# Feed-forward up-projection: the high weights times high and low tokens in one 512-column matmul

## What was changed

In the chunks 1 to 21 of each up-projection a block has two matmuls: the high weights times high and low tokens side by side (512 columns, one full bank), and the low weights times the high tokens (256 columns), added into the second half of that bank. The high and low tokens are now one tensor, so that one operand can reach both. A chunk takes two banks, of the pairs 0, 6, 2, 4; ScalarE copies the two second halves to SBUF, and VectorE adds them to the first halves in PSUM. The taps then run as before, VectorE's two groups of taps placed at different pieces. The down-projection, which uses banks 0 to 3, waits for the taps of chunk 20. Chunk 0 keeps its old form.

```diff
--- before.py
+++ after.py
@@ -83,7 +83,7 @@
     ("fg_sums", "fg_z0 fg_z fg_one_more fg_step fg_sums fg_cut fg_cq"), ("fg_log", "fg_abs fg_exp fg_log"),
     ("fg_logits", "fg_logits fg_sums_turned"), ("fg_soft", "fg_masked fg_max fg_neg fg_inverse"),
     ("dl_soft", "dl_biased dl_max dl_neg dl_inverse dl_p_first"), ("dl_reach", "dl_iota dl_causal dl_reach"),
-    ("dl_dist", "dl_dist dl_dist_ready"), ("up_taps", "tap taps"), 
+    ("dl_dist", "dl_dist dl_dist_ready"), ("up_taps", "up_sum tap taps"), ("up_act", "up_cross up_read"),
     ("up_gate", "sigmoid gated_unit"),
 ) for name in names.split()}
 
@@ -269,8 +269,8 @@
         self.bft = sb("bft", [48, 1])
         self.wh, self.wl = (nc.alloc_sbuf_tensor_at(n, [128, NPIECE, PIECE], F32R, offset=split_at + 4 * CH * i)
                             for i, n in enumerate(("wh", "wl")))
-        self.xh, self.xl = (nc.alloc_sbuf_tensor_at(n, [128, KD, T], F32R, offset=split_at + 4 * CH * i)
-                            for i, n in ((2, "xh"), (3, "xl")))
+        self.xhl = nc.alloc_sbuf_tensor_at("xhl", [128, 2, KD, T], F32R, offset=split_at + 8 * CH)
+        self.xh, self.xl = (self.xhl[:, i, :, :] for i in range(2))
         self.left = {"qd": [nc.alloc_sbuf_tensor_at(n, [128, KD, T], F32R, offset=ring_at + 4 * CH * i)
                             for n, i in (("qh", 10), ("ql", 11))]}
         self.decay, self.wfh, self.wfl = (nc.alloc_sbuf_tensor_at(n, [128, 384], F32R, offset=f_at + 4 * (13568 + 384 * i))
@@ -530,6 +530,24 @@
                 if k % 4 == 3:
                     t.then_inc(*self.up("w_used", q))
                     yield q
+
+    def tensor_features_wide(self, stage, p, bank):
+
+        pe, PS = self.pe, self.PS
+        for j in range(2):
+            sums = PS[:, bank + j, :].rearrange("p (i t) -> p i t", i=2)
+            for k in range(8):
+                q = p + 2 * j + k // 4
+                a = k % 4 * 128
+                if k % 4 == 0:
+                    pe.wait_ge(self.low_made(q))
+                if j == 0 and k % 2 == 0:
+                    pe.wait_ge(self.at("x_lo", stage, k // 2))
+                h, l = self.weight(q)
+                pe.e.matmul(sums, h[:, a:a + 128], self.xhl[:, :, k, :], start=k == 0, stop=False)
+                t = pe.e.matmul(sums[:, 1, :], l[:, a:a + 128], self.xh[:, k, :], start=False, stop=k == 7)
+                if k % 4 == 3:
+                    t.then_inc(*self.up("w_used", q))
 
     def tensor_columns(self, stage, p, banks):
 
@@ -2682,10 +2700,15 @@
                 [F[:, 7680 + i * 512:8192 + i * 512].rearrange("p (k t) -> p k t", k=2) for i in range(2)])
 
     def ffn_bank(self, n):
-        return 4 + n % 4
+        return (0, 6, 2, 4)[n % 4]
 
     def ffn_sums(self, n):
-        return self.bank2(self.ffn_bank(n)) if n else self.first_chunk("up")
+        b = self.ffn_bank(n)
+        return self.PS[:, b:b + 2, 0:256]
+
+    def ffn_cross(self, n):
+        b, a = self.ffn_bank(n), 8704 + n % 2 * 512
+        return self.PS[:, b:b + 2, 256:512], self.F[:, a:a + 512].rearrange("p (k t) -> p k t", k=2)
 
     def ffn_tensor(self, layer, before):
         pe, at = self.pe, self.at
@@ -2696,10 +2719,11 @@
             if n == 0:
                 self.tensor_first_chunk(stage, p)
                 continue
-            pe.wait_ge(at("taps", layer, n - 4) if n >= 4 else at("x_lo", stage, n))
-            for _ in self.tensor_features(stage, p + 4 * n, self.ffn_bank(n)):
-                pass
+            if n >= 4:
+                pe.wait_ge(at("taps", layer, n - 4))
+            self.tensor_features_wide(stage, p + 4 * n, self.ffn_bank(n))
         p = PIECES[down]
+        pe.wait_ge(at("taps", layer, 20))
         for q in range(10):
             for _ in self.tensor_out(down, p, 22, q):
                 pass
@@ -2722,42 +2746,58 @@
         for n in range(22):
             for j in range(4):
                 self.scalar_split_after(p + 4 * n + j)
-                if j == 2 and n % 2:
+                if j == 0 and n:
+                    self.ffn_scalar_tap(layer, n - 1)
+                if j == 3 and n % 2:
                     i = n // 2
                     act.wait_ge(at("taps", layer, n - 1))
                     act.e.activation(th[i % 2], acc[i % 2][0], ACT.Tanh, scale=0.5).then_inc(*up("up_tanh", layer, i))
-                if n in (17, 19) and j == 3:
-                    q = (n - 17) // 2
+                if n in (18, 20) and j == 1:
+                    q = (n - 18) // 2
                     self.scalar_split_x(down, q, G[:, 2 * q:2 * q + 2, :], at("joined", layer, q))
-            i, side = n // 2, n % 2
-            act.wait_ge(at("w_used", p + 4 * n + 3))
-            if i >= 2:
-                act.wait_ge(at("joined", layer, i - 2))
-            for j in range(2):
-                k = (0 if side else 22) + 2 * i + j
-                t = act.e.activation(acc[i % 2][side][:, j, :], self.ffn_sums(n)[:, j, :], ACT.Identity,
-                                     scale=cw[:, k, 2:3], bias=cb[:, k:k + 1])
-            t.then_inc(*up("up_read", layer, n))
+            if n:
+                cross, copy = self.ffn_cross(n)
+                act.wait_ge(at("w_used", p + 4 * n + 3))
+                if n >= 3:
+                    act.wait_ge(at("up_sum", layer, n - 2))
+                act.e.activation(copy, cross, ACT.Copy).then_inc(*up("up_cross", layer, n))
+        self.ffn_scalar_tap(layer, 21)
         p = PIECES[down]
         ready = (lambda q: [at("joined", layer, q), at("w_used", p - 1)])
         self.out_scalar(down, p, 22, ready, 2)
 
-    def ffn_vector_taps(self, layer, n):
+    def ffn_scalar_tap(self, layer, n):
+        act, at, up = self.act, self.at, self.up
+        G, acc, th = self.ffn_views()
+        cw, cb = self.col(f"fcw{layer}").rearrange("p (c k) -> p c k", c=44), self.col(f"fcb{layer}")
+        i, side = n // 2, n % 2
+        act.wait_ge(at("up_sum", layer, n) if n else at("w_used", PIECES[f"up{layer}"] + 3))
+        if i >= 2:
+            act.wait_ge(at("joined", layer, i - 2))
+        for j in range(2):
+            k = (0 if side else 22) + 2 * i + j
+            t = act.e.activation(acc[i % 2][side][:, j, :], self.ffn_sums(n)[:, j, :], ACT.Identity,
+                                 scale=cw[:, k, 2:3], bias=cb[:, k:k + 1])
+        t.then_inc(*up("up_read", layer, n))
+
+    def ffn_vector_sum(self, layer, n):
+        cross, copy = self.ffn_cross(n)
+        self.dve.wait_ge(self.at("up_cross", layer, n))
+        self.dve.e.tensor_tensor(self.ffn_sums(n), self.ffn_sums(n), copy, ALU.add).then_inc(*self.up("up_sum", layer, n))
+
+    def ffn_vector_taps(self, layer, n, s):
 
         dve, at, up = self.dve, self.at, self.up
         G, acc, th = self.ffn_views()
         cw = self.col(f"fcw{layer}").rearrange("p (c k) -> p c k", c=44)
         i, side = n // 2, n % 2
         dst, ps = acc[i % 2][side], self.ffn_sums(n)
-        dve.wait_ge(at("up_read", layer, n))
-        for s in (1, 2):
-            if s == 2:
-                dve.wait_ge(at("tap", layer, n))
-            for j in range(2):
-                k = (0 if side else 22) + 2 * i + j
-                t = dve.e.scalar_tensor_tensor(out=dst[:, j, s:256], in0=ps[:, j, 0:256 - s], scalar=cw[:, k, 2 - s:3 - s],
-                                               in1=dst[:, j, s:256], op0=ALU.mult, op1=ALU.add)
-            t.then_inc(*(up("tap", layer, n) if s == 1 else up("taps", layer, n)))
+        dve.wait_ge(at("up_read", layer, n) if s == 1 else at("tap", layer, n))
+        for j in range(2):
+            k = (0 if side else 22) + 2 * i + j
+            t = dve.e.scalar_tensor_tensor(out=dst[:, j, s:256], in0=ps[:, j, 0:256 - s], scalar=cw[:, k, 2 - s:3 - s],
+                                           in1=dst[:, j, s:256], op0=ALU.mult, op1=ALU.add)
+        t.then_inc(*(up("tap", layer, n) if s == 1 else up("taps", layer, n)))
 
     def ffn_vector_join(self, layer, i):
         dve, at, up = self.dve, self.at, self.up
@@ -2778,15 +2818,18 @@
         for n in range(22):
             for j in range(4):
                 self.vector_split_after(p + 4 * n + j)
-                if j == 0 and n:
-                    self.ffn_vector_taps(layer, n - 1)
-                if j == 2 and n and n % 2 == 0:
+                if j in (1, 2) and n:
+                    self.ffn_vector_taps(layer, n - 1, j)
+                if j == 3 and n:
+                    self.ffn_vector_sum(layer, n)
+                if j == 0 and n >= 3 and n % 2:
                     self.ffn_vector_join(layer, n // 2 - 1)
-                if n in (17, 19) and j == 3:
-                    q = (n - 17) // 2
+                if n in (18, 20) and j == 1:
+                    q = (n - 18) // 2
                     self.vector_split_x(down, q, G[:, 2 * q:2 * q + 2, :])
         p = PIECES[down]
-        self.ffn_vector_taps(layer, 21)
+        for s in (1, 2):
+            self.ffn_vector_taps(layer, 21, s)
```

## The program it belongs to

```python
def conv_ffn(h, w_up, conv_w, conv_b, w_down):
    u = h @ w_up
    c = u.shape[-1]
    u = lax.conv_general_dilated(
        u, conv_w[:, None, :].astype(u.dtype), window_strides=(1,),
        padding=[(CONV_WIDTH - 1, 0)],
        dimension_numbers=("NWC", "WIO", "NWC"),
        feature_group_count=c) + conv_b
    a, gate = jnp.split(u, 2, axis=-1)
    return (jax.nn.silu(gate) * a) @ w_down
...
def second_block(...):
    ...
    for layer in range(DEPTH):
        ...
        x = x + conv_ffn(rms_norm(x, ffn_norm_g[layer]), ffn_w_up[layer], ffn_conv_w[layer],
                         ffn_conv_b[layer], ffn_w_down[layer])
```

## Baseline

| | |
|---|---|
| time, median of 3 runs | 1746.47 us (1746.22 to 1746.64) |
| span of the profiled execution | 1744.0 us |
| PE busy | 1698.6 us (97%) |
| DVE busy | 793.5 us (45%) |
| ACT busy | 624.6 us (36%) |
| granted TensorE clock, 1250 to 1350 us | 1.00 |

### Its profile

How to read it: one execution, slowest core, us unless ns; L and a number is a source line. 1 busy time by engine, 2 the same in 40 slices (tenths; PEclk the granted TensorE clock), 3 DMA queues, 4 the chain that set the end, 5 groups by cost and what they waited for, 6 DMA issues and landing times.

```text
span 1744.0 us, 23928 instructions
## 1 busy us (share of the span) xinstructions
PE 1698.6 (97%) x9970; PEld 1111.4 (64%) x9970; DVE 793.5 (45%) x1524; ACT 624.6 (36%) x1199; POOL 131.3 (8%) x152
## 2 busy tenths in 40 slices
PE   9999999998999999999999989999999999999998
PEld 8974334433334974344433333887999899789997
DVE  6961111111003781111111102866888677868885
ACT  6541100000003661000010002656666564756665
POOL 0000000000001000000000002231111011301101
PEclk9999999999899999999999999999999999999999
DMA  9869999999999799999999999533555544435550
GB/s 384 337 255 411 424 429 429 427 428 427 425 425 419 300 377 396 421 429 428 429 427 428 425 425 419 181 125 142 186 177 193 193 169 146 145 134 174 189 194 24
DMA packets 56948, 544.90 MB, mean 312 GB/s; under 512 B 6400, under 2 KB 6400, under 8 KB 8832
## 3 DMA queue, kind: packets, MB, share of 16 engines
q1 hardware_dynamic: 56416, 542.14, 77.2%
q10 hardware_dynamic: 416, 1.13, 0.2%
HBM read 542.19 MB, written 1.05 MB: 311 GB/s over the span
## 4 chain that ended last, share of the span: by engine, by line
PE 80%; DMA 14%; DVE 4%; ACT 1%; issue 1%; POOL 0%; ACTq 0%; SPq 0%; POOLq 0%; DVEq 0%
PE PS L1285 26%; DMA ring<-in_w 14%; PE PS L440 13%; PE PS L442 13%; PE PS L441 13%; PE PS L1339 2%; PE PS L1267 2%; PE PS L1485 2%; PE PS L999 1%; PE PS L1301 1%; PE PS L2028 1%; PE PS L1353 1%; DVE wl L411 1%; PE PS L1458 1%; DVE sm L629 0%
## 5 line engine op out<-in xcount | busy, mean ns | idle before, releaser
L1285 PE MATMUL PS<-ring,F 128*64 128x512 f32 x1984 | 446.2, 597 | 23.6 <-DMA ring<-in_w 14.7
L411 DVE TENSOR_TENSOR wl<-ring,wh 128x512 fp32r<-128x512 f32 x496 | 359.9, 743 | 139.0 <-ACT wh L405 136.3
L405 ACT ACTIVATE wh<-ring 128x512 fp32r<-128x512 f32 x504 | 315.0, 630 | 270.5 <-PE PS L442 247.1
L1285 PEld LDWEIGHTS PS<-ring,F 128*64 128x64 f32 x1984 | 140.6, 137 | 305.7 <-issue 275.1
L440 PE MATMUL PS<-xh,wl 128*128 128x256 f32 x1136 | 326.7, 288 | 1.8 <-issue 1.8
L441 PE MATMUL PS<-xl,wh 128*128 128x256 f32 x1136 | 321.3, 283 | 0.0
L442 PE MATMUL PS<-xh,wh 128*128 128x256 f32 x1136 | 321.3, 283 | 0.0
L440 PEld LDWEIGHTS PS<-xh,wl 128*128 128x128 f32 x1136 | 217.7, 192 | 4.7 <-issue 3.0
L441 PEld LDWEIGHTS PS<-xl,wh 128*128 128x128 f32 x1136 | 217.8, 192 | 0.5
L442 PEld LDWEIGHTS PS<-xh,wh 128*128 128x128 f32 x1136 | 217.8, 192 | 0.0
L440 PE MATMUL PS<-wh,xl 128*128 128x512 f32 x320 | 129.7, 405 | 0.2 <-DVE F L2569 0.2
(11 more groups left out here) (445 smaller groups left out, 2039.8 us busy)
## 6 DMA issues: line engine op xcount, KB each, us to landing
ring<-in_w SPq DMA_DIRECT2D x98, 2048.0 KB, 25.3
ring<-in_w SPq DMA_DIRECT2D x68, 1024.0 KB, 11.3
ring<-in_ffn_up SPq DMA_DIRECT2D x44, 1024.0 KB, 4.9
early<-in_w SPq DMA_DIRECT2D x16, 2048.0 KB, 26.3
F<-in_w SPq DMA_DIRECT2D x15, 2048.0 KB, 26.2
F<-in_w SPq DMA_DIRECT2D x22, 1024.0 KB, 10.7
ring<-in_ffn_down SPq DMA_DIRECT2D x22, 1024.0 KB, 4.9
ZX<-in_w SPq DMA_DIRECT2D x7, 2048.0 KB, 26.3
```

What stands on the lines that cost most here:

```text
L405: act.e.activation(self.wh[:, p % NPIECE, :], self.piece_source(p), ACT.Copy).then_inc(*self.up("w_hi", p))
L411: dve.e.tensor_tensor(self.wl[:, p % NPIECE, :], self.piece_source(p), f32(self.wh[:, p % NPIECE, :]), ALU.subtract).then_inc(*self.up("w_ ...
L1285: t = pe.e.matmul(PS[64 * half:64 * half + 64, bank, :], lhs(k), weights[:, a:a + 512], start=(k == 0), stop=(k == 7))
```

## Timing with the edit

New time over old: 1.0098, so slower.

The changed kernel takes 1763.88 us (1763.01 to 1764.63), against 1746.35 us for the kernel before in the same runs: 17.5 us slower, a ratio of 1.0098 (95% interval 1.0086 to 1.0110). The profiled execution has a span of 1762.3 us, 18.3 us more than before. The forecast was 1743.0 us, a gain of 3.5 us, with a range up to 1751.5 us; the change goes the other way.

A forecast was written before the change was run, and what follows sets the result against it. It took TensorE to set the up-projection's pace, with VectorE becoming the limit by a little after the change. Saving 8.9 us, less about 2.5 to 3 us per layer for VectorE's lag and hand-over, gave 1743.0 us, range 1737.5 to 1751.5 us.

The forecast's parts named there:

- a slowdown of over 0.2%: Whole kernel: slower than before by over 0.2%, chance 0.22, against 0.45 for faster and 0.33 for within 0.2%.
- TensorE's saving: Up-projection blocks: 360 ns becomes 347 ns, 0.21 us saved per chunk, 8.9 us over 42 chunks.
- VectorE would become the limit by a little: Up-projection chunks: VectorE needs 5.66 to 5.74 us, TensorE 5.55 us; 2 to 4 us kept in all.
- The cost of the pass itself: VectorE's added pass over 128x512 per up-projection chunk: about 0.61 us back to back, from 688 ns of a similar operation.
- rival path: Up-projection: VectorE's sum costs 0.9 us with waits, a chunk about 5.95 us, total 1754.5 us; no separate chance given.
- The hand-over to the down-projection: Up-projection's end: TensorE waits for chunk 20's taps, 1 to 2.5 us per layer, or nothing new if VectorE's lag held it.
- has room for its copy: Up-projection: ScalarE, busy 31.49 of 50 us, can take on the added copy.

## Afterwards

### Why the prediction was wrong

The main cause first. The changed kernel is 17.5 us slower because ScalarE issues its tap read, which waits for VectorE's new sum, ahead of the weight split that VectorE needs next. The two engines then work hand to hand: two chunks take 12.03 us, although TensorE needs 11.31 us and VectorE has idle time. With the tap read alone moved to after that split the kernel took 1748.35 us in place of 1763.88 us, with the same work on every engine. The two profiled executions differ by 17.3 us, and the first layer shows where: counted from the last matmuls ahead of the up-projection, the chunks end 5.8 us earlier with the tap read moved, the wait before the down-projection is 1.2 us shorter, and 1.6 us at half clock are gone. That is 8.6 us per layer.

The forecast gave a slowdown of over 0.2% a chance of 0.22. The steps, one by one:

- **TensorE's saving was mis-sized.** The forecast took 227 ns for a 512-column matmul from the down-projection and 120 ns for a 256-column one, 13 ns saved per block and 8.9 us in all. In the up-projection a pair starts every 353 ns (two chunks of 32 blocks in 11.31 us), so 7 ns are saved, 0.11 us per chunk, 4.4 us over 42 chunks. With VectorE's sum left out (the result then lacks the products of a high and a low part) the kernel gained 2.3 us in total. The 512-column start distance is not one number in this kernel: in the kernel before, the same down-projection has 0.233 us with the operand `down_gh` and 0.227 us with `xh`. The Trainium skill, "TensorE: Matmul & The Clock Gate", section "Wait — 56ns, not 53.3ns?", puts the fixed cost of a warm matmul at about 2.5 ns beyond its columns; one matmul less per block would by that be an estimated 2.5 x 672 = 1.7 us. The direction agrees with this trace, and the measured 7 ns per block decides the size.
- **"VectorE would become the limit by a little" failed, and it is the step that turned the sign.** The forecast added busy times, 5.05 + 0.61 to 0.69 us, and compared 5.66 to 5.74 us with TensorE's 5.55 us. The cost of the pass itself was right (694 ns each, 0.60 us back to back), but the sum of busy times was too high: it came to about 5.4 us per chunk (44.63 of 50 us at 6.02 us per chunk). Part of the difference is that each of the four weight splits of a chunk took 820 ns on average in the kernel before and 782 ns in the changed one (1230 to 1330 us), 0.15 us per chunk. So VectorE's work fits: with only the tap read moved it does all of it at 5.65 us per chunk. Busy time does not see that the new sum sits between two ScalarE instructions. The chain through both engines is 6.35 and 5.68 us per chunk, 6.02 us on average, 0.25 us over the kernel before. The forecast's rival path, a sum that costs 0.9 us with its waits, gave 5.95 us per chunk and 1754.5 us; it was the nearer one, but it named no loop and left out what follows.
- **The hand-over to the down-projection was named but too small.** The forecast had 1 to 2.5 us per layer, or nothing where VectorE's lag held TensorE already. Measured are 3.4 us per layer, on top of the lag, and 1.6 and 1.5 us more in the two layers, where TensorE's granted clock was 0.50 after the idle stretch. It isn't a cost of the banks either: with the last chunks moved to other banks the kernel took 1764.22 us, and the wait (3.15 us) stood at the fifth weight piece instead. Whatever VectorE is late by at the end of the stage is paid there. With the tap read moved the wait was 2.2 us, so the size of the forecast holds once the loop is gone.
- **ScalarE "has room for its copy" was right as a load and wrong as a conclusion.** It is busy 33.33 of 50 us, but while it waits for the sum at the tap read, every split behind it waits too.

With the tap read moved, the two waits of 2.2 us take back what TensorE gains in the chunks (4.4 us), and the profiled execution took 1746.29 us, no more than the kernel before. The median is still about 2 us above it, because other executions of the same kernel took up to 1750.62 us, while the kernel before stayed between 1745.28 and 1747.18 us beside them. Slow starts after the waits, in some executions only, would make such a difference, but no trace of a longer execution is there to show it.

### What to carry to other kernels

When a change adds a step that goes from one engine to another and back, add up the round trip through both instruction queues in their program order, and compare that loop with the pace of the bottleneck; sums of busy time can say that it fits where the loop does not. An instruction that waits for the other engine belongs behind those that the other engine will need first: one such move was worth 15.5 us here. Removing a wait at the place where the profile shows it gains nothing when the engine behind it is late for everything, as the bank change showed: 1764.22 us with the loop in place. With the tap read and the tanh already moved, the same bank change gave 2.5 us (1750.72 to 1748.23 us).

### What the runs showed of the hardware

- GpSimd's 128x512 multiplication and VectorE's split, both of two SBUF operands, did not run side by side: a split that takes 0.68 us alone took 1.50 and 1.73 us beside it. The Trainium skill, "SBUF — State Buffer", section "Who interferes with whom", says that a VectorE instruction with two SBUF inputs contends with a GpSimd instruction that reads SBUF, and that the one that comes later is blocked; the trace agrees, with GpSimd starting at 1267.02 us and the split at 1267.13 us. With tap read and tanh moved it went the other way round: a split started at 1263.38 us, GpSimd's multiplication at 1263.62 us, and that multiplication took 1.60 us in place of 1.29 us. What this costs depends on which split it meets. With the tanh alone moved the lengthened split lay in the chain, and the kernel took 1771.02 us in place of 1763.88 us.
- TensorE's granted clock fell to 0.50 (1.2 GHz) after idle stretches of 3.40 and 3.41 us in the changed kernel, at once in the first layer and 1.3 us after the restart in the second. The same slow starts, 0.43 us apart, followed idle stretches of 2.90 and 2.86 us (tap read and tanh moved) and of 3.15 and 3.17 us (banks moved), in both layers. They did not follow those of 2.16 us (tap read moved) and 2.04 us (tap read, tanh and banks moved). But the length of the idle stretch does not settle it. In the run with the tanh alone moved, one of two nearly equal stretches was followed by twelve slow steps and the other by none; the lines are the first start after each, then the granted clock behind them (last number but two):

```profile
1350.94 0.80 PE L440 MATMUL PS<-wh,down_gl 128*128 128x512 f32 x1 [3.36 <-DVE F L2803]
...
1702.83 0.50 PE L440 MATMUL PS<-wh,down_gl 128*128 128x512 f32 x1 [3.37 <-DVE F L2803]
...
1351.50:1356.50 5.00, 5.00 (x13) 0.50 0.62 210
1703.00:1710.00 7.00, 7.00 (x31) 1.00 0.43 150
```

- What the slow starts cost can be read from two kernels. Counted from the last matmuls ahead of the up-projection, the next stage starts 2.2 us later with tap read and tanh moved (a stall of 2.90 us, then slow starts) than with the tap read alone (2.16 us, no slow starts). The longer stall is 0.7 us of it, and the slow starts lose 1.5 us in that execution.
